# Four banks for the turned cache keys, and the samples' pieces of a step placed elsewhere among the links of two attention units

## The chip, the cores and the metric

One core of one Trainium2 chip. The metric is the time of one execution on the device, in microseconds (us); the median of several runs is compared.

## The reference

One decoder layer for two groups of requests: a prompt of 512 tokens, and 8 samples of 8 tokens each, which have a cache of 2048 keys and values per head. The stages are a token mixer (retention, and attention with three dilations), attention into a memory, and a mixture of experts. The change lies in the mixer's attention. For the prompt, and for the samples:

```
kpos, rel = ...                       # three patterns: (window, dilation) = (128,1), (512,4), (2048,16)
s = q . k * Dh**-0.5 - slope * (rel * dil);  s = where(valid, s, -inf)
m = max(s);  p = exp(s - m);  l = sum(p);  o = p . v / l
# samples: the keys and values are gathered from cache_win_k / cache_win_v (2048 rows each)
# the three patterns are merged by their softmax denominators
```

All arithmetic of this stage is in float32.

## The kernel before

The stages run one after the other with a barrier after some of them; `mix` is the attention stage, from about 253 to 477 us. It interleaves two kinds of work by an order that is written out by hand for each engine, and every hand-over is a semaphore.

**Units** `u` = 0 to 15 belong to the prompt: 4 blocks of 128 queries by 4 pairs of heads. Unit u has 128, 256, 384 or 512 key columns (units 0-3, 4-7, 8-11, 12-15). Its links are: `att_scores` (TensorE, L893, into banks 5 and 6), `att_maxima` (VectorE, L1125 adds a table, L1130 takes the maximum), `att_exps` (ScalarE, L1028), `att_recip` (VectorE, L1134), `att_norms` (ScalarE, L1035), `att_turn` (TensorE, L901), `att_store` (ScalarE, L1044), `att_values` (TensorE, L911) and `att_out` (VectorE, L1139), after which the next unit may start.

**Pieces** of sample n (0 to 7): `keys(n, part)` turns 10 chunks of 128 cache keys by a product with the identity (TensorE, L923, four a chunk), chunks 0 to 4 in part 0 and 5 to 9 in part 1. Even chunks go through bank 0 and are stored by VectorE (L1145), odd ones through bank 7 and are stored by ScalarE (L1050). `scores(n)` (L934, L938) writes banks 2, 3 and 4, `biased` (VectorE, L1154 to L1164) adds a table and takes the maximum, `exps` (ScalarE, L1058) the exponentials, `turn_probs` (TensorE, L946, L949) turns them through banks 2, 3 and 4, `store_probs` stores them (ScalarE L1064 to L1067, VectorE L1170). `products` (TensorE, L962) multiplies by the cache values into bank 1; `window_out` (VectorE, L1179) divides, `window_turn` (L968) turns and `window_store` (L1184) stores.

A **step** i (0 to 6) holds the units 2i+1 and 2i+2, the end of sample i's work and the start of sample i+1's. Around the steps stand unit 0 with sample 0's keys and scores, and at the end unit 15 with sample 7's probabilities and products.

**Loads.** SyncE (SP) issues the cache: keys and values have one buffer each, in two halves. Of each sample there are, for keys as for values, six DMAs of 256 KB with rows of 2 KB (the far part, L776) and one of 1024 KB (the near part, L778): five in half 0, one far and the near one in half 1. A key half is loaded again as soon as it is turned; values of sample b-1 come after both key halves of sample b, and after the products of sample b-2:

```
for b in range(1, NB):
    for half in range(2):
        sp.wait_ge(kt_done, (b - 1) * KC + (HC, KC)[half])
        win.load(sp, b, 0, half)
    if b > 1:
        sp.wait_ge(wpv_done, b - 1)
        for half in range(2):
            win.load(sp, b - 1, 1, half)
```

(`win.load(sp, b, is_v, half)`.) After sample 7's keys are turned, the rows of x are loaded again (L850, L851), then the last values, then the weights of the next stage (`w_o`, L152).

Of the kernel before, what the change touches and what calls it, by code (L numbers as in the profile page):

```python
# [41 lines left out]
P = 128  # L42
# [3 lines left out]
NB, LS = 8, 8  # L46
# [5 lines left out]
NP = H // 2  # L52
# [728 lines left out]
def mix(nc, m, a):  # L781
# [21 lines left out]
    HC = win.HALF  # L803
# [17 lines left out]
    hv = lambda ap, h=H: ap.rearrange("p (h d) -> p h d", h=h)  # L821
    UNITS = [(qb, q) for qb in range(SEQ // P) for q in range(NP)]
    NU = len(UNITS)
    KBANK, SBANK, MISC, ABANK = (0, 7), (2, 3, 4), 1, (5, 6)
    OUT_BANKS = (4, 5, 6, 7)
    far_half = lambda n: range(0, HC) if n == 0 else range(HC, KC)

    with nc.Block() as block:
# [32 lines left out]
        def _(pe):  # L861
# [34 lines left out]
            def att_turn(u):  # L896
                n = UNITS[u][0] + 1
                for e in range(2):
                    pe.wait_ge(nm_done, 2 * u + e + 1)
                    for j in range(n):  # L900
                        last = pe.transpose(m.bank[ABANK[e]][:, j * P:(j + 1) * P], pb[:, e, j * P:(j + 1) * P], m.ident[:, :])  # L901
                    last.then_inc(pt_done, 1)

            def att_values(u):

                qb, q = UNITS[u]
                pe.wait_ge(pt_ev, 2 * u + 2)
                for j in range(qb + 1):
                    for e in range(2):
                        h = 2 * q + e  # L910
                        last = pe.matmul(half(m.bank[ABANK[1]], e)[:, :P], z[VA][:, j, h * HD:(h + 1) * HD],  # L911
                                         pt[:, e, j * P:(j + 1) * P], start=(j == 0), stop=(j == qb),
                                         skip_group_check=True)
                last.then_inc(pv_done, 1)

            def keys(n, part):

                pe.wait_ge(win.k_in[part], (n + 1) * 16 * win.COUNT[part])
                for c in far_half(part):
                    if n * HC + c // 2:  # L920
                        pe.wait_ge(kt_ev[c % 2], n * HC + c // 2)
                    for q in range(NP):
                        last = pe.transpose(m.bank[KBANK[c % 2]][:, q * P:(q + 1) * P],  # L923
                                            win.k[part][:, c % HC, q * P:(q + 1) * P], m.ident[:, :])
                    last.then_inc(kt_done, 1)

            def scores(n):
                if n:
                    pe.wait_ge(wpt_ev, 4 * n)
                for j, (lo, k) in enumerate(((0, 512), (512, 512), (1024, TAIL))):  # L930
                    for par in range(2):
                        pe.wait_ge(kt_ev[par], n * HC + ((lo + k) // P + 1 - par) // 2)
                    for q in range(NP):
                        last = pe.matmul(m.bank[SBANK[j]][32 * q:32 * q + 32, :k], wq_all[:, n, q, :], kt[:, q, lo:lo + k],  # L934
                                         start=True, stop=True)
                    if j == 2:
                        for q in range(NP):
                            last = pe.matmul(m.bank[SBANK[2]][32 * q:32 * q + 32, k:k + NS], wq_all[:, n, q, :], ka_t[:, q, SEQ:T],  # L938
                                             start=True, stop=True)
                    last.then_inc(ws_done, 1)  # L940

            def turn_probs(n):

                pe.wait_ge(wex_done, n + 1)
                for c in range(KC):
                    last = pe.transpose(m.bank[SBANK[c // 4]][:, c % 4 * P:(c % 4 + 1) * P], wpb[:, c * P:(c + 1) * P], m.ident[:, :])  # L946
                    if c in (3, 7):
                        last.then_inc(wpt_done, 1)
                pe.transpose(m.bank[SBANK[2]][:NS, 2 * P:3 * P], wpb[:, KC * P:], m.ident[:, :]).then_inc(wpt_done, 1)  # L949

            def products(n):

                pe.wait_ge(wpt_ev, 4 * n + 4)
                if n:
                    pe.wait_ge(o_ev, 2 * n)
                for half_ in range(2):
                    pe.wait_ge(win.v_in[half_], (n + 1) * 16 * win.COUNT[half_])
                for c in range(KC + 1):
                    for q in range(NP):
                        v = win.v[c // HC][:, c % HC, q * P:(q + 1) * P] if c < KC else z[VA][:NS, NT - 1, q * P:(q + 1) * P]  # L960
                        p = wpt[:, c, 32 * q:32 * q + 32] if c < KC else wpt[:NS, KC, 32 * q:32 * q + 32]
                        last = pe.matmul(m.bank[MISC][32 * q:32 * q + 32, 0:P], p, v, start=(c == 0), stop=(c == KC),  # L962
                                         skip_group_check=True)
                last.then_inc(wpv_done, 1)

            def window_turn(n):
                pe.wait_ge(ow_done, n + 1)
                pe.transpose(m.bank[MISC][:, P:2 * P], ow[:], m.ident[:, :]).then_inc(ot_done, 1)  # L968
# [12 lines left out]
            for i in range(NB - 1):  # L981
                att_scores(2 * i + 1)
                keys(i + 1, 0)
                if i:
                    window_turn(i - 1)
                att_turn(2 * i + 1)
                turn_probs(i)
                att_values(2 * i + 1)
                att_scores(2 * i + 2)
                keys(i + 1, 1)  # L990
                scores(i + 1)
                att_turn(2 * i + 2)
                products(i)
                att_values(2 * i + 2)
            att_scores(NU - 1)
            window_turn(NB - 2)
            turn_probs(NB - 1)
            att_turn(NU - 1)
            att_values(NU - 1)
            products(NB - 1)  # L1000
            window_turn(NB - 1)

        @block.scalar
        def _(act):
# [16 lines left out]
            def att_exps(u):  # L1021
                n = (UNITS[u][0] + 1) * P
                for e in range(2):
                    act.wait_ge(mx_done, 2 * u + e + 1)
                    if u:
                        act.wait_ge(pt_done, 2 * u - 1 + e)
                    c = slice(2 * u + e, 2 * u + e + 1)
                    act.activation(pb[:, e, :n], sb[:, e, :n], ACT.Exp, bias=m.amx[:, c],  # L1028
                                   accum_out=m.asum[:, c]).then_inc(ex_done, 1)
# [16 lines left out]
            def store_key(n, c):  # L1046
                act.wait_ge(kt_done, n * KC + c + 1)
                if n:
                    act.wait_ge(ws_done, 3 * n)
                act.activation(kt[:, :, c * P:(c + 1) * P], m.bank[KBANK[1]][:].rearrange("p (q n) -> p q n", q=NP),  # L1050
                               ACT.Copy).then_inc(kt_ev[1], 1)

            def exps(n):
# [19 lines left out]
            att_norms(0)  # L1073
            att_store(0)
            for i in range(NB - 1):
                att_exps(2 * i + 1)
                for c in (1, 3):
                    store_key(i + 1, c)
                exps(i)
                att_norms(2 * i + 1)  # L1080
                att_store(2 * i + 1)
                store_probs(i)
                att_exps(2 * i + 2)
                for c in (5, 7, 9):
                    store_key(i + 1, c)
                att_norms(2 * i + 2)
                att_store(2 * i + 2)
            att_exps(NU - 1)
            exps(NB - 1)
            att_norms(NU - 1)  # L1090
            store_probs(NB - 1)
            att_store(NU - 1)
# [6 lines left out]
        def _(dve):  # L1099
# [41 lines left out]
            def store_key(n, c):  # L1141
                dve.wait_ge(kt_done, n * KC + c + 1)
                if n:
                    dve.wait_ge(ws_done, 3 * n)
                dve.tensor_copy(kt[:, :, c * P:(c + 1) * P], m.bank[KBANK[0]][:].rearrange("p (q n) -> p q n", q=NP)  # L1145
                                ).then_inc(kt_ev[0], 1)

            def biased(n):
# [47 lines left out]
            att_out(0)  # L1196
            for i in range(NB - 1):
                att_maxima(2 * i + 1)
                for c in (0, 2, 4):
                    store_key(i + 1, c)  # L1200
                if i:
                    window_store(i - 1)
                att_recip(2 * i + 1)
                store_probs(i)
                att_out(2 * i + 1)
                att_maxima(2 * i + 2)
                for c in (6, 8):
                    store_key(i + 1, c)
                att_recip(2 * i + 2)
                biased(i + 1)  # L1210
                window_out(i)
                att_out(2 * i + 2)
            att_maxima(NU - 1)
            window_store(NB - 2)
            att_recip(NU - 1)
            store_probs(NB - 1)
            att_out(NU - 1)
            window_out(NB - 1)
            window_store(NB - 1)


# [1288 lines left out]
```

## Time and profile before

| | |
|---|---|
| median of 3 runs | 1164.22 us (1159.87 to 1168.87) |
| the profiled execution | 1166.59 us, its span 1164.8 us |
| TensorE busy | 907.8 us, 78% |
| VectorE, ScalarE busy | 530.1 us (46%), 356.8 us (31%) |
| `mix` | about 253 to 477 us |
| granted TensorE clock, mean | 0.896 |

Busy times are sums over the whole span. TensorE matmuls overlap with their weight loads (PEld). A granted clock of 1.00 is 2.4 GHz, one of 0.50 is 1.2 GHz; a mean in between is a stretch with parts at each.

### The profile page before, as it was taken

To read this page: it belongs to the slowest core of one execution; us is meant where nothing else is said; L and a number is where in the kernel's file an instruction comes from. 1 tells how busy PE (TensorE), PEld (TensorE's weight loads), DVE (VectorE), ACT (ScalarE), POOL (GpSimd) and SP (SyncE) were. 2 spreads that over 40 slices of the span, in tenths; PEclk is the share of its full clock that TensorE was granted. 3 is DMA by queue.
4 is the path that set the end of the run, shared out by engine and by line. 5 is a ranking of instruction groups with operands and counts; after the bars stand their busy time and mean duration, and the time that the engine had idled before them with its cause. 6 is when DMAs were issued, how large, how long until landed. Compare 5 with 4: busy or idle time off the path is not lost. (4 is left out here: it accounts for less than half of the span.)

```text
span 1164.8 us, 14355 instructions
## 1 busy us (share of the span) xinstructions
PE 907.8 (78%) x5702; PEld 640.0 (55%) x5702; DVE 530.1 (46%) x873; ACT 356.8 (31%) x641; POOL 121.0 (10%) x144
## 2 busy tenths in 40 slices
PE   2989999985787776796969868769553998887790
PEld 2877888873554554685858756558452443332230
DVE  3456556734455444334545655533144343322324
ACT  4533322322444444425355424332300010000010
POOL 1100006530000000000201300000101111111100
PEclk9999999997999888797979979989755999988995
DMA  7022221448777664622460135471283899999957
GB/s 252 2 72 73 73 92 43 143 126 269 226 227 210 198 194 158 228 73 72 145 217 4 69 110 217 181 291 70 66 365 145 328 422 420 421 420 420 421 242 259
DMA packets 80135, 231.87 MB, mean 199 GB/s; under 512 B 23104, under 2 KB 23744, under 8 KB 65600
## 3 DMA queue, kind: packets, MB, share of 16 engines
q1 hardware_dynamic: 68784, 219.61, 52.2%
q0 software_dynamic: 4608, 9.45, 2.1%
q10 hardware_dynamic: 6672, 1.85, 0.7%
q8 instruction: 47, 0.77, 0.3%
q14 instruction: 24, 0.20, 0.1%
HBM read 219.47 MB, written 18.74 MB: 205 GB/s over the span
## 5 line engine op out<-in xcount | busy, mean ns | idle before, releaser
L2090 PE MATMUL bank<-gate_up,slot_rows_t 128*64 128x512 f32 x512 | 126.3, 650 | 27.4 <-DMA gate_up<-w_exp_up 25.5
L2090 PEld LDWEIGHTS bank<-gate_up,slot_rows_t 128*64 128x64 f32 x512 | 41.8, 150 | 109.8 <-issue 76.3
L358 PE MATMUL bank<-in_wh,in_hth 128*128 128x512 f32 x224 | 90.8, 405 | 3.1 <-DVE in_wl L302 3.1
L359 PE MATMUL bank<-in_wl,in_hth 128*128 128x512 f32 x224 | 89.0, 397 | 0.0
L360 PE MATMUL bank<-in_wh,in_htl 128*128 128x512 f32 x224 | 89.0, 397 | 0.0
L2297 DVE TENSOR_TENSOR slot_rows_t<-bank,g_moe 128x512 f32<-128x512 f32 x32 | 20.7, 687 | 149.5 <-PE bank L2084 149.5
L923 PE MATMUL bank<-ident,k_half 128*128 128x128 f32 x320 | 52.4, 308 | 34.5 <-ACT window_k_t L1050 17.0
L923 PEld LDWEIGHTS bank<-ident,k_half 128*128 128x128 f32 x320 | 38.7, 155 | 50.3 <-ACT window_k_t L1050 21.9
L2104 PE MATMUL bank<-down,hidden_t 128*64 128x512 f32 x256 | 58.5, 597 | 8.4 <-issue 7.3
L2250 ACT ACTIVATE swish<-bank 128x256 f32<-128x256 f32 x16 | 6.2, 385 | 178.6 <-PE bank L2090 178.6
L358 PEld LDWEIGHTS bank<-in_wh,in_hth 128*128 128x128 f32 x224 | 43.1, 193 | 12.8 <-issue 3.5
L360 PEld LDWEIGHTS bank<-in_wh,in_htl 128*128 128x128 f32 x224 | 43.1, 192 | 9.4
L359 PEld LDWEIGHTS bank<-in_wl,in_hth 128*128 128x128 f32 x224 | 43.1, 192 | 8.7
L302 DVE TENSOR_TENSOR in_wl<-in_w,in_wh 128x1024 fp32r<-128x1024 f32 x28 | 32.4, 1220 | 22.0 <-ACT in_wh L235 22.0
L1145 DVE COPY window_k_t<-bank 128x512 f32<-128x512 f32 x40 | 27.5, 688 | 31.5 <-PE bank L923 31.5
L1028 ACT ACTIVATE probs<-scored,att_max 128x128 f32<-128x128 f32 (+3 forms) x32 | 17.7, 553 | 73.1 <-DVE att_max L1130 73.1
L208 POOL TENSOR_SCALAR stat<-stat 128x1 f32<-128x1 f32 (+1 forms) x12 | 3.0, 248 | 355.4 <-ACT mem_normed L224 286.9
L2104 PEld LDWEIGHTS bank<-down,hidden_t 128*64 128x64 f32 x256 | 20.2, 136 | 35.6 <-issue 35.6
L447 ACT ACTIVATE z<-bank 128x512 f32<-128x512 f32 (+1 forms) x35 | 20.4, 588 | 57.3 <-PE bank L360 47.7
L235 ACT ACTIVATE in_wh<-in_w 128x1024 fp32r<-128x1024 f32 x28 | 27.3, 1045 | 22.4 <-DMA in_w<-w_in 22.4
L2074 POOL DMA_INDIRECT slot_rows<-moe_rows_dram,slot_token x16 | 16.5, 1031 | 162.4 <-PE bank L2084 111.6
L358 PE MATMUL bank<-back_wh,back_hth 128*128 128x512 f32 x64 | 25.8, 403 | 9.1 <-DVE back_wl L302 9.1
(377 smaller groups left out, 2017.0 us busy)
## 6 DMA issues: line engine op xcount, KB each, us to landing
gate_up<-w_exp_gate SPq DMA_DIRECT2D x32, 1024.0 KB, 21.5
gate_up<-w_exp_up SPq DMA_DIRECT2D x32, 1024.0 KB, 24.2
down<-w_exp_down SPq DMA_DIRECT2D x32, 1024.0 KB, 23.5
in_w<-w_in SPq DMA_DIRECT2D x7, 2048.0 KB, 8.4
k_half<-cache_win_k SPq DMA_DIRECT2D x48, 256.0 KB, 7.2
v_half<-cache_win_v SPq DMA_DIRECT2D x48, 256.0 KB, 4.6
k_half<-cache_win_k SPq DMA_DIRECT2D x8, 1024.0 KB, 5.6
v_half<-cache_win_v SPq DMA_DIRECT2D x8, 1024.0 KB, 8.2
```

Of the source, the lines that this page charges most:

```text
L235: act.activation(wh[b % 2][:, part(i)], w[b % 2][:, part(i)], ACT.Copy).then_inc(wh_done, 1)
L302: dve.tensor_tensor(wl[b % 2][:, part(i)], w[b % 2][:, part(i)], wh[b % 2][:, part(i)].bitcast(F32), ALU.subtract).then_inc(wl_done, 1)
L358: pe.matmul(o, hi, wh[b % 2][:, c, :], start=(c == 0), stop=False)
L359: pe.matmul(o, hi, wl[b % 2][:, c, :], start=False, stop=False)
L360: last = pe.matmul(o, lo, wh[b % 2][:, c, :], start=False, stop=(c == C8 - 1))
L447: return act.activation(z[ZB[b]][:rows(t), t, :], bank[:rows(t), :], ACT.Copy)
L923: last = pe.transpose(m.bank[KBANK[c % 2]][:, q * P:(q + 1) * P], win.k[part][:, c % HC, q * P:(q + 1) * P], m.ident[:, :])
L1028: act.activation(pb[:, e, :n], sb[:, e, :n], ACT.Exp, bias=m.amx[:, c], accum_out=m.asum[:, c]).then_inc(ex_done, 1)
L1145: dve.tensor_copy(kt[:, :, c * P:(c + 1) * P], m.bank[KBANK[0]][:].rearrange("p (q n) -> p q n", q=NP)).then_inc(kt_ev[0], 1)
L2090: last = pe.matmul(bank[64 * h:64 * h + 64, :], B.xt[k % 2][:, c, 64 * h:64 * h + 64], B.gu[k % 3][h][:, :, c, :], start=(c == 0), stop=(c ...
L2104: last = pe.matmul(m.bank[4 + j][64 * h:64 * h + 64, :], B.hidt[n % 2][:, k, 64 * h:64 * h + 64], B.dn[n % 3][h][:, k, 512 * j:512 * j + 5 ...
L2297: dve.tensor_tensor(B.xt[k % 2][:, 4 * j:4 * j + 4, :], four(m.bank[j][:]), over(m.g_moe[:, 4 * j:4 * j + 4], P), ALU.mult).then_inc(xt_ev, 1)
```

## The change

- The turned keys go through four banks, 0, 7, 2 and 3: chunk c uses `KEY_BANK[c]`. Banks 2 and 3 are also those of the samples' scores and turned probabilities. `keys` waits for the store that used the bank before, for the biasing (chunks 2, 3) and for the stored probabilities (chunks 6, 7).
- `scores` waits for four stores of each parity before its first two parts, `turn_probs` for the stores of chunks 2 and 3 of the next sample.
- The order: `turn_probs(i)` and `products(i)` move into the first unit of step i, on either side of `att_turn`; `window_turn(i)` comes in the second unit of the same step. On ScalarE `exps(i)` comes first in the step and `store_probs(i)` before `att_store`. VectorE's pieces move with them. SP's order stays as it is.

```diff
-    KBANK, SBANK, MISC, ABANK = (0, 7), (2, 3, 4), 1, (5, 6)
+    SBANK, MISC, ABANK = (2, 3, 4), 1, (5, 6)
+    KEY_BANK = (0, 7, 2, 3, 0, 7, 2, 3, 0, 7)
...
                 for c in far_half(part):
-                    if n * HC + c // 2:
-                        pe.wait_ge(kt_ev[c % 2], n * HC + c // 2)
+                    stored = n * HC + (c // 2 - 1 if c >= 4 else 0)
+                    if stored:
+                        pe.wait_ge(kt_ev[c % 2], stored)
+                    if n and c in (2, 3):
+                        pe.wait_ge(wsb_done, 4 * n)
+                    if n and c in (6, 7):
+                        pe.wait_ge(wpt_ev, 4 * n)
                     for q in range(NP):
-                        last = pe.transpose(m.bank[KBANK[c % 2]][:, q * P:(q + 1) * P],
+                        last = pe.transpose(m.bank[KEY_BANK[c]][:, q * P:(q + 1) * P],
...
                     for par in range(2):
-                        pe.wait_ge(kt_ev[par], n * HC + ((lo + k) // P + 1 - par) // 2)
+                        pe.wait_ge(kt_ev[par], n * HC + (4 if j < 2 else HC))
...
                 pe.wait_ge(wex_done, n + 1)
+                if n + 1 < NB:
+                    for par in range(2):
+                        pe.wait_ge(kt_ev[par], (n + 1) * HC + 2)
...
             for i in range(NB - 1):
                 att_scores(2 * i + 1)
                 keys(i + 1, 0)
-                if i:
-                    window_turn(i - 1)
+                turn_probs(i)
                 att_turn(2 * i + 1)
-                turn_probs(i)
+                products(i)
                 att_values(2 * i + 1)
                 att_scores(2 * i + 2)
                 keys(i + 1, 1)
                 scores(i + 1)
                 att_turn(2 * i + 2)
-                products(i)
+                window_turn(i)
                 att_values(2 * i + 2)
             att_scores(NU - 1)
-            window_turn(NB - 2)
             turn_probs(NB - 1)
             att_turn(NU - 1)
+            products(NB - 1)
             att_values(NU - 1)
-            products(NB - 1)
             window_turn(NB - 1)
...
             for i in range(NB - 1):
+                exps(i)
                 att_exps(2 * i + 1)
                 for c in (1, 3):
                     store_key(i + 1, c)
-                exps(i)
                 att_norms(2 * i + 1)
+                store_probs(i)
                 att_store(2 * i + 1)
-                store_probs(i)
                 att_exps(2 * i + 2)
...
+            exps(NB - 1)
             att_exps(NU - 1)
-            exps(NB - 1)
...
                 att_maxima(2 * i + 1)
-                for c in (0, 2, 4):
+                for c in (0, 2):
                     store_key(i + 1, c)
+                att_recip(2 * i + 1)
+                store_key(i + 1, 4)
                 if i:
                     window_store(i - 1)
-                att_recip(2 * i + 1)
                 store_probs(i)
                 att_out(2 * i + 1)
                 att_maxima(2 * i + 2)
+                window_out(i)
                 for c in (6, 8):
                     store_key(i + 1, c)
                 att_recip(2 * i + 2)
                 biased(i + 1)
-                window_out(i)
                 att_out(2 * i + 2)
...
             store_probs(NB - 1)
+            window_out(NB - 1)
             att_out(NU - 1)
-            window_out(NB - 1)
             window_store(NB - 1)
```

## Rows read from the trace of the kernel before

**Rows 1.** Windows of steps 0, 1, 3, 4, 6: us, busy, clock, DMA share, GB/s.
```profile
282.98:304.99 22.01, 16.66 (x191) 11.75 (x191) 10.37 (x25) 9.32 (x26) 0.00 (x0) 0.84 0.58 177
304.99:327.03 22.04, 16.91 (x198) 11.85 (x198) 11.16 (x27) 9.96 (x26) 0.00 (x0) 0.92 0.77 239
...
350.23:374.91 24.68, 18.35 (x211) 11.88 (x211) 12.23 (x27) 11.24 (x26) 0.00 (x0) 0.93 0.72 214
374.91:402.29 27.38, 20.42 (x217) 13.88 (x217) 12.77 (x27) 11.80 (x26) 0.00 (x0) 0.88 0.64 193
...
430.63:460.74 30.11, 21.79 (x228) 14.53 (x228) 13.84 (x27) 12.96 (x26) 0.00 (x0) 0.89 0.53 166
```
**Rows 2.** Waits in `mix`: who waited for whom, us in total, times, longest.
```profile
PE bank L923 <- ACT window_k_t L1050: 17.0, 14, 3.0
PE bank L923 <- DVE window_k_t L1145: 15.2, 10, 6.5
```
**Rows 3.** Timeline, second unit of step 3 (384 columns): start, length, instructions [idle before].
```profile
359.98 0.92 PE L893 MATMUL bank<-ka_t,qa_t 64*128 64x384 f32 x4 [0.39 <-DVE ht L1139]
...
363.65 0.58 ACT L1050 ACTIVATE window_k_t<-bank 128x512 f32<-128x512 f32 x1
364.28 1.09 PE L923 MATMUL bank<-ident,k_half 128*128 128x128 f32 x8 [2.36 <-ACT window_k_t L1050]
...
365.62 1.12 PE L923 MATMUL bank<-ident,k_half 128*128 128x128 f32 x4 [0.25 <-ACT window_k_t L1050]
...
370.95 1.55 DVE L1164 TENSOR_REDUCE win_stat<-window_scored 128x1 f32<-128x1344 f32 x1
...
370.96 2.39 PE L962 MATMUL bank<-v_half,window_probs_t 128*32 128x128 f32 x80
...
374.91 0.92 PE L893 MATMUL bank<-ka_t,qa_t 64*128 64x384 f32 x4 [0.40 <-DVE ht L1139]
```
**Rows 4.** Timeline, first unit of step 4 (384 columns).
```profile
378.45 2.10 PE L923 MATMUL bank<-ident,k_half 128*128 128x128 f32 x12 [1.60 <-DVE window_k_t L1145]
...
380.40 1.40 ACT L1058 ACTIVATE window_probs<-window_scored,win_stat 128x1344 f32<-128x1344 f32 x1
...
382.49 1.51 PE L901 MATMUL bank<-ident,probs 128*128 128x128 f32 x6 [1.83 <-ACT probs L1035]
...
387.43 0.92 PE L893 MATMUL bank<-ka_t,qa_t 64*128 64x384 f32 x4 [0.39 <-DVE ht L1139]
```
**Rows 5.** Timeline, second units of step 0 (128 columns) and 6 (512).
```profile
294.14 0.49 PE L893 MATMUL bank<-ka_t,qa_t 64*128 64x128 f32 x4 [0.39 <-DVE ht L1139]
...
444.62 1.13 PE L893 MATMUL bank<-ka_t,qa_t 64*128 64x512 f32 x4 [0.40 <-DVE ht L1139]
...
449.75 1.09 PE L923 MATMUL bank<-ident,k_half 128*128 128x128 f32 x8 [2.98 <-ACT window_k_t L1050]
```
**Rows 6.** Timeline of the SP queue: the DMAs' issue.
```profile
373.77 3.75 SPq L776 DMA_DIRECT2D v_half<-cache_win_v  x6
377.56 0.59 SPq L778 DMA_DIRECT2D v_half<-cache_win_v  x1
380.58 3.11 SPq L776 DMA_DIRECT2D k_half<-cache_win_k  x5
```
**Rows 7.** Landing: V issued at 373.77, then keys at 380.58.
```profile
DMA to landing us min/median/max: 3.5/4.7/7.8
...
DMA to landing us min/median/max: 5.5/6.1/6.4
```
**Rows 8.** Windows while far pieces, then while a near piece is moved.
```profile
351.00:357.00 6.00, 3.08 (x22) 2.13 (x22) 3.80 (x10) 4.17 (x10) 0.00 (x0) 1.00 0.98 264
369.20:371.70 2.50, 2.50 (x58) 1.74 (x51) 2.14 (x5) 0.87 (x2) 0.00 (x0) 1.00 0.95 387
```
**Rows 9.** Timeline, the end of `mix`.
```profile
452.24 1.76 SPq L850 DMA_DIRECT2D x<-x_prompt  x4
...
463.63 0.59 SPq L778 DMA_DIRECT2D v_half<-cache_win_v  x1
...
476.46 0.41 DVE L1184 COPY ht<-bank 64x32 f32<-64x32 f32 x2 [0.42 <-PE bank L968]
```

More of the change, by code:

```diff
@@ L1049, in store_key @@
                     act.wait_ge(ws_done, 3 * n)
-                act.activation(kt[:, :, c * P:(c + 1) * P], m.bank[KBANK[1]][:].rearrange("p (q n) -> p q n", q=NP),
+                act.activation(kt[:, :, c * P:(c + 1) * P], m.bank[KEY_BANK[c]][:].rearrange("p (q n) -> p q n", q=NP),
                                ACT.Copy).then_inc(kt_ev[1], 1)
@@ L1144, in store_key @@
                     dve.wait_ge(ws_done, 3 * n)
-                dve.tensor_copy(kt[:, :, c * P:(c + 1) * P], m.bank[KBANK[0]][:].rearrange("p (q n) -> p q n", q=NP)
+                dve.tensor_copy(kt[:, :, c * P:(c + 1) * P], m.bank[KEY_BANK[c]][:].rearrange("p (q n) -> p q n", q=NP)
                                 ).then_inc(kt_ev[0], 1)
```

## The prediction

> **What bounds the kernel now.** I read the windows first, then the waits, then one step in the timeline, then the SP queue. The diff touches `mix` alone, which runs from about 253 to 477 us. Its seven middle steps take 22.0 to 30.1 us each (the two not shown lie between their neighbours), with TensorE busy for 76% of the first and 72% of the last, and the DMA engines for 53 to 77% [rows 1]. No resource is full, so a step is a chain of links: scores, maxima, exponentials, turning, storing. TensorE stands idle 32 us in all before the turns of the cache keys, because two banks alternate between four writers [rows 2]. In the second unit of step 3, TensorE has written both key banks and waits 2.36 us, because ScalarE takes bank 7 away only after the two exponentials of the unit, at 363.65. The scores follow, and the samples' products (370.96) stand between them and the next unit at 374.91 [rows 3]. The first unit of a step has the same idle, and the samples' exponential (1.40 us, 380.40) stands between the key stores and the unit's own norms, so that the unit's turn comes at 382.49 [rows 4]. After `mix` everything waits for its last instruction, so I let a gain there reach the end in full: later stages begin with a barrier, and the later loads hang on them.
>
> **Four banks, second unit (keys 5 to 9).** Chunks 5, 6, 7, 8 now wait for no store of their own part: 5 uses bank 7 (chunk 1, stored a unit ago), 6 and 7 the scores' banks, 8 bank 0. Only the ninth waits for chunk 5's store. Chunks 7 and 8 started at 364.28 and chunk 9 came two bank turns later, at 365.62. Now chunk 9 starts where chunk 7 did, 364.28, and ends 0.65 us on (eight turns take 1.09): 4.95 us after the unit's first instruction at 359.98, where it was 365.62 + 1.12, or 6.75 (the clock was low there). The gain is 1.8 us before the scores, 1.3 of it in the order alone [rows 3]. At 512 columns the same wait ends 5.13 us after the start [rows 5], 0.83 later than at 384; by the same slope I take 3.5 for 256 and 2.7 for 128. The scores' new wait for four stores of each parity costs nothing: chunk 7's store, second in ScalarE's queue, ends within 0.1 us of chunk 9's turn.
>
> **Products moved to the first unit.** They leave the second unit, where they and the values took 3.95 us from 370.96 to 374.91 [rows 3]. The samples' reduce (370.95 plus 1.55) still has to end before `att_out`, so 2.0 us are gained, not 2.7. Together: 14.9 us becomes 14.9 - 1.8 - 2.0 = 11.1 at 384 columns.
>
> **First unit.** It takes the products (2.7 us). It loses the wait before chunk 2 (1.60 us) and the samples' exponential between stores and norms (1.40 us) [rows 4], the latter now under VectorE's maxima. The probabilities' turn now fills the time in which TensorE waited for the norms. It waits for the stores of chunks 2 and 3, behind which the unit's own turn queues: ScalarE ends chunk 3 two stores of 0.6 us after the exponentials (which end 363.65 - 359.98 = 3.7 after the unit's start), at 4.9. By eight turns in 1.09 us [rows 3] the samples' 11 take 1.5 and the unit's six 0.8 (stores beside them), so the products begin at 7.3 and the unit ends at 11.3, where it was 12.5: 1.2 gained. New waits on the scores' biasing and on the stored probabilities are met a unit before.
>
> **What is late next: the values' load.** This is the term I think decides. `products(i+1)` needs V(i+1). SP's order is untouched: keys(i+2) half 1 after the ninth chunk of `keys(i+1, 1)`, then V(i+1). Before, the use came a full step after the issue; now it comes in the next first unit. The gate "products(i) done" is free now, so V is issued 1.25 us after the ninth chunk: two issues of half 1 at 0.6 us, then six of V in 3.75 and the near one [rows 6]. V alone took from 373.77 to 377.56 + 7.8 = 385.4, or 11.6 us, [rows 6, 7]. So the time T from the last key turn to V landed is 1.25 + 11.6 = 12.9 if half 1 costs nothing. Half 1 is 1.31 MB, 3.4 us at 387 GB/s [rows 8]; if V stands behind all of it, T is 15.2. A count of bytes gives a third value: V and the next half 0 took from 373.77 to 383.1 + 6.4 = 389.5, so 15.7 us [rows 6, 7]; with four far pieces (1.05 MB at 264 GB/s, 4.0 us) replaced by a near one (1.05 MB at 387, 2.7 us) [rows 8], 14.4. I take 14.5, because both transfers keep the engines busy and the bytes must be paid.
>
> The links alone would want V at: 11.1 - 4.95 = 6.2 to the end of the second unit, plus 7.3, so 13.5 us after the last key turn at 384 columns; less at narrow ones (about 10 at 128 and 256), 15 at 512. So V comes last in the narrow steps by 3 to 4 us, at 384 by 1, at 512 hardly. The far pieces, with rows of 2 KB, ran at 264 GB/s with the engines 98% busy, the near one at 387 [rows 8]. The Trainium skill, "DMA: Bandwidth & Descriptors", Specifications, has line rate from 512 B upward (fabric ceiling 435 GB/s); by that rule T would be an estimated 11.1 us (3.9 MB at 435, and the page's 2 us ahead), and V would be on time from 384 columns on. The trace differs: the far pieces stayed at 61% of it.
>
> **The sum.** From V landed to the next second unit's start are 3.95 us (products, values, `att_out`), from there to the ninth chunk 3.35, 4.15, 4.95 or 5.8 us (128 to 512 columns). A cycle between the starts of second units is thus 22.6 us where the second unit has 256 columns, 23.4 at 384, 24.2 at 512. Now: second unit of step 0 starts at 294.14, that of step 6 at 444.62 [rows 5]. New:
> - step 0: the products make its first unit 1.7 longer (keys come late there, the clock is low): 295.8. Ninth chunk 299.15, plus 14.5 and 3.95: second unit of step 1 at 317.6, which is 2.7 later than now.
> - steps 1 to 5: 2 x 22.6 + 2 x 23.4 + 24.2 = 116.2, so the second unit of step 6 starts at 433.8. Gain 10.8.
> - end: now 444.62 to 476.87, 32.25 us [rows 5, 9]. New: 5.8 to the ninth chunk; then x (issued at 452.24, right behind it) precedes V(7): x is 2.2 MB, 5.7 us at 387 GB/s, so V(7) lands about 5.7 + 11.6 = 17.3 after the chunk (now its last piece is only issued at 463.63, 11.4 after); products 2.7, values and last turn 1.8: 27.6. Gain 4.6.
> Together 15.4 us at an undisturbed clock.
>
> **TensorE's clock.** In steps of 22 to 25 us the mean granted clock is 0.84 to 0.93, in the wide ones 0.88 [rows 1]: 3 to 7 us of a step are spent at 1.2 GHz, and half of that, 1.5 to 3.3, is lost. These spells follow idle stretches: after the 1.83 us before 382.49 six turns take 1.51 us [rows 4] where they would take 0.8. Idle before V is of that kind, and products and values (3.6 us) are what comes after it, on the path. Bounds per cycle are 0 and 1.7 us; I take 1.0, as the low spell catches a part of them, over seven cycles: 7 us. Forecast gain 15.4 - 7 = 8.4. The profiled run is 1166.59 us (span 1164.8 and 1.8 around it) against a median of 1164.22; the gain taken from the median gives **1156 us** (in a profile, a span of 1156.4).
>
> **Rivals.**
> - A, the forecast: V's load bounds steps 1 to 5. T from 13.5 to 15.2 and clock losses of 4 to 10 us give 1148 to 1163. Chance 0.62.
> - B, V is on time (T under 12.9, or half 1 and V share the engines well): the links alone bound. Units of 8.6 to 12.5 us each from 295.8 on end `mix` 31 us earlier; less 4 for the clock, 27: 1137 us. For it: the DMA engines are busy under 80% of every step. Against: those engines are full while V is in flight. Chance 0.14.
> - C, slower: the same chain with more on it (half 1 wholly ahead, and the next half 0 beside). The next half 0 is issued (3.1 us, five pieces) while the end of V is in flight, and takes from it: T = 15.2 + 1.1 = 16.3. That is 1.8 us in each of six cycles and 1 at the end, 11.8; and every V wait turns the clock down for the full 1.7 in seven cycles, 12. Sum: -15.4 + 11.8 + 12 = +8.4: 1173 us. It decides from the point where T and the clock's loss together exceed 16.7 us. Against: SP issues half 0 a good 9 us after V's first piece. Chance 0.07.
> - D, it doesn't do what it says: the idle before the keys only moves before the products, one for one, and the end of `mix` stays within 3 us. It needs T near 15.5 and most of the clock's loss. 1164 us. Chance 0.17.
>
> **How the numbers follow.** Faster by more than 1% is under 1152.6, about what a measurement of this kernel can tell from no change. B is there whole but for its edge (0.13), and a third of A (0.21): 0.34. Slower by over 1%, above 1175.9: part of C, 0.04. Within: 0.62. The range takes in A and D and reaches toward both others: 1143 to 1169; it leaves out most of B and of C.
>
> **What the profile after would show.** The keys' idle falls from 32 us to under 15. TensorE shows a DMA `v_half` wait, or an unnamed idle, before the products of steps 1 to 5: 3 to 4 us in the narrow ones, 1 at 384 columns. Steps 1 and 2 take 21 to 23 us, no better than now, steps 4 to 6 about 24. The SP queue issues V right behind half 1. If the products start with no wait, B holds. What would make me wrong: T off by more than 1.5 us, since it counts six times; a low clock in other places than now; and anything after `mix` that does not move with it.

## The result, and the profile after

The changed kernel is slower: a median of 1177.83 us (17 runs) against 1167.04 (17 runs) for the kernel before, ratio 1.0097 with a 95% interval of 1.0076 to 1.0117. The profiled execution took 1179.86 us with a span of 1178.1. `mix` ends at 488.17 where it ended at 476.87 [rows 9], 11.3 us later; what follows it took 2 us more, which was not followed.

The windows of steps 1 to 6, which answer to rows 1 (columns as there):

```profile
304.44:328.66 24.22, 16.23 (x199) 12.38 (x199) 10.88 (x27) 9.46 (x27) 0.00 (x0) 0.93 0.74 215
328.66:356.07 27.41, 17.36 (x205) 13.04 (x205) 11.32 (x27) 10.15 (x27) 0.00 (x0) 0.88 0.66 193
356.07:381.52 25.45, 17.49 (x211) 12.98 (x211) 11.96 (x27) 10.97 (x27) 0.00 (x0) 0.93 0.71 207
381.52:411.75 30.23, 18.82 (x217) 13.93 (x217) 12.49 (x27) 11.31 (x27) 0.00 (x0) 0.89 0.61 176
411.75:445.01 33.26, 21.35 (x223) 14.62 (x223) 13.02 (x27) 12.48 (x27) 0.00 (x0) 0.85 0.62 178
445.01:471.80 26.79, 21.25 (x228) 14.69 (x228) 13.65 (x27) 12.88 (x27) 0.00 (x0) 0.87 0.49 161
```

Step 0 (281.07 to 304.44) took 23.4 us, 1.4 more than before. Steps 1, 2, 4 and 5 grew by 2 to 5 us, step 3 by 1, and only step 6, the last, is shorter (26.8 in place of 30.1) [rows 1]. The waits in `mix` say why (engine, line, what it waited for: us, times, longest):

```profile
PE bank L971 <- DMA v_half<-cache_win_v: 34.0, 6, 7.2
...
PE bank L929 <- ACT window_k_t L1057: 9.2, 7, 2.1
...
PE bank L929 <- DVE window_k_t L1152: 8.7, 6, 5.6
```

The idle before the key turns fell from 32 us to 18 [rows 2], as meant. In its place TensorE waits 34 us for the values. The timeline of steps 3 and 4, TensorE and the SP queue (SPq) together:

```profile
375.76 0.66 PE L929 MATMUL bank<-ident,k_half 128*128 128x128 f32 x4 [1.49 <-ACT window_k_t L1057]
...
377.66 4.24 SPq L776 DMA_DIRECT2D v_half<-cache_win_v  x6
...
381.94 0.59 SPq L778 DMA_DIRECT2D v_half<-cache_win_v  x1
...
385.75 3.11 SPq L776 DMA_DIRECT2D k_half<-cache_win_k  x5
...
395.64 4.49 PE L971 MATMUL bank<-v_half,window_probs_t 128*32 128x128 f32 x80 [7.20 <-DMA v_half<-cache_win_v]
```

The last key chunk is turned at 376.42. Half 1 and then V are issued behind it, the next sample's half 0 is issued at 385.75, while V is still on its way, and V's near piece, issued at 381.94, lands 13.6 us later:

```profile
DMA to landing us min/median/max: 13.6/13.6/13.6
```

That is T = 19.1 us from the end of the last key turn to the landing of V. The products then take 4.49 us where they took 2.39 [rows 3]: the windows (us, busy, granted clock, DMA share, GB/s) show TensorE at 1.2 GHz during the idle and in the products behind it.

```profile
393.00:395.00 2.00, 0.00 (x0) 0.54 1.05 247
...
396.00:397.00 1.00, 1.00 (x28) 0.50 0.17 57
```

T in each step of the kernels below, and whether an instruction-fetch transfer (queue q8 of the DMA view) ran within 5 us after that turn (*). The 5 us fit these traces; the expectation for the last of them, written before it was taken, has 4:

| kernel | step 0 | 1 | 2 | 3 | 4 | 5 |
|---|---|---|---|---|---|---|
| changed | 14.8 | 17.5* | 15.1 | 19.1* | 18.8* | 15.7 |
| changed, second trace | 14.6 | 17.1* | 14.6 | 19.9* | 19.3* | 14.3 |
| order only | 14.7 | 18.4* | 14.8 | 18.9* | 19.2* | 15.8 |
| next keys held back | 14.4 | 15.6* | 14.5 | 18.9* | 16.7* | 14.5 |
| turns while waiting | 14.3 | 20.3* | 19.2* | 19.4* | 18.7* | 16.1* |
| program shifted | 17.2 | 17.1* | 20.4* | 15.2 | 19.0* | 18.0* |

### The profile page after: what moved, and what is told of

Same layout as the page of the kernel before. It is cut to its first block and busy times, and to the rows that moved or that the text cites. A ratio compares the mean times of both kernels' runs of the same rounds, so it can differ in the third digit from the quotient of the medians.

```text
span 1178.1 us, 14390 instructions
## 1 busy us (share of the span) xinstructions
PE 907.6 (77%) x5702; PEld 644.4 (55%) x5702; DVE 528.1 (45%) x873; ACT 353.6 (30%) x641; POOL 120.9 (10%) x144
## 5 line engine op out<-in xcount | busy, mean ns | idle before, releaser
L929 PE MATMUL bank<-ident,k_half 128*128 128x128 f32 x320 | 45.1, 295 | 22.6 <-ACT window_k_t L1057 9.2
L971 PE MATMUL bank<-v_half,window_probs_t 128*32 128x128 f32 x640 | 29.9, 368 | 34.4 <-DMA v_half<-cache_win_v 34.0
L358 PEld LDWEIGHTS bank<-in_wh,in_hth 128*128 128x128 f32 x224 | 43.2, 193 | 12.9 <-issue 3.5
L971 PEld LDWEIGHTS bank<-v_half,window_probs_t 128*32 128x32 f32 x640 | 27.5, 152 | 36.3 <-issue 35.6
L447 ACT ACTIVATE z<-bank 128x512 f32<-128x512 f32 (+1 forms) x35 | 20.4, 588 | 55.6 <-PE bank L360 45.9
L1146 DVE COPY ht<-bank 128x128 f32<-128x128 f32 x16 | 4.6, 289 | 68.4 <-PE bank L912 68.2
## 6 DMA issues: line engine op xcount, KB each, us to landing
gate_up<-w_exp_up SPq DMA_DIRECT2D x32, 1024.0 KB, 24.7
```

The lines of the kernel that those rows point to most:

```text
L358: pe.matmul(o, hi, wh[b % 2][:, c, :], start=(c == 0), stop=False)
L929: last = pe.transpose(m.bank[KEY_BANK[c]][:, q * P:(q + 1) * P], win.k[part][:, c % HC, q * P:(q + 1) * P], m.ident[:, :])
```

## The experiments

Times are medians beside runs of the kernel before on the same chip (1163.0 to 1164.6), with the ratio's interval.

**Values first.** SyncE's order alone changes:

```diff
 for b in range(1, NB):
+    sp.wait_ge(kt_done, (b - 1) * KC + HC)
+    win.load(sp, b, 0, 0)
+    if b > 1:
+        sp.wait_ge(wpv_done, b - 1)
+        for half in range(2):
+            win.load(sp, b - 1, 1, half)
+    sp.wait_ge(kt_done, b * KC)
+    win.load(sp, b, 0, 1)
-    (both key halves, then the values)
+(the last values likewise ahead of x)
```

> The changed kernel, with one change in SyncE's order: sample b-1's values are issued before the second key half of sample b (as soon as the products that free their buffer are done), and the last values before the rows of x. Theory V (the values' load is the late link: 34 us of TensorE waits and the low clock behind them): the waits for v_half fall under 5 us, the links alone set the steps, and the time falls to 1135 to 1147 us, 20 to 32 under the kernel before. Rival L (the new order of the links is itself the slower one, and the wait only moves): no faster than the kernel before, 1165 to 1175.

Measured: 1131.29 us, ratio 0.9731 (0.9697 to 0.9765), the fastest of all and 4 us under the range that I expected. There is no wait for `v_half`. Step 3 shows the products at 2.39 us:

```profile
336.85 0.70 PE L895 MATMUL bank<-ka_t,qa_t 64*128 64x256 f32 x4 [0.74 <-DVE ht L1147]
...
342.93 2.39 PE L972 MATMUL bank<-v_half,window_probs_t 128*32 128x128 f32 x80 [0.19 <-ACT window_probs_t L1075]
...
356.72 0.92 PE L895 MATMUL bank<-ka_t,qa_t 64*128 64x384 f32 x4 [0.40 <-DVE ht L1147]
```

Step 3 takes 356.72 - 336.85 = 19.9 us, where it took 24.7 before and 25.5 in the changed kernel. Theory V stands, L falls: the order of the links is good, and the load in the wrong place took all that it gained.

**No value loads.** The changed kernel, with the products of all samples made from sample 0's values, so the seven other loads are left out and the samples' outputs are not the layer's.

> The changed kernel with the values of sample 0 used for all samples: the loads of the other seven (18 MB) are left out, and so is the wait for them. Theory V: the links alone remain, 1134 to 1144 us. Rival L: 1165 to 1178 us, since the links are the bound. It also bounds from below what any earlier issue of the values can give.

Measured: 1134.43 us, 0.9754 (0.9701 to 0.9807); span 1131.7 beside 1127.0 of values first, with unit 15 starting at 427.25 beside 426.62. So values first hides the loads whole: leaving them out brings nothing more in the steps.

**Banks only, order only.** The parts of the diff by themselves: `KEY_BANK` and its waits with all pieces in the old order; and the new order with two banks.

> Four banks, with every piece in the order of the kernel before. Theory V: the products keep their place a step behind the issue of the values, so no wait for v_half; the ninth key chunk comes 1.3 to 1.8 us earlier in seven second units, so 1155 to 1159 us, 8 to 12 under the kernel before. Rival L (the banks help nothing, since ScalarE's exponentials hold the keys anyway): within 3 us of the kernel before.

Measured: 1144.07 us, 0.9862 (0.9808 to 0.9916): faster by 20 us, about twice what I expected. By the traces (1141.3 beside 1164.8 us of span) the seven second units are 10.0 us shorter in sum, as expected, and unit 0 and the seven first units 4 us, which I had not counted. Of the rest, 3.6 us lie ahead of unit 0 and 5.8 after `mix`, where the banks change nothing. The changed kernel's own two traces start unit 0 at 261.86 and 259.62, so part of it is how executions differ; why the median moved by 20 us and not by 14 is open.

> The order of the changed kernel with the two banks of the kernel before. Theory V: the values' chain runs from the last key turn, which comes 1.3 to 2 us later in each unit with two banks, so the chain is longer by that in six cycles: 1184 to 1192 us, v_half waits as in the changed kernel. Rival L: if the borrowed banks are what costs, this is the faster one of the two: 1165 us or less.

Measured: 1187.27 us, 1.021 (1.0166 to 1.0254), as theory V has it. Set against the changed kernel, the banks are worth 9 us by the medians, 12 by the ratios, even in the chain through the load.

**Order and values first, with two banks.**

> The changed order with the values issued ahead of the second key half, as in the fastest kernel so far, but with the two key banks of the kernel before. It prices the banks where the values are not the bound: the key turns come 1.3 to 2 us later in each of 14 units, so 18 to 24 us slower than that kernel (1131): 1149 to 1155, still faster than the kernel before, by the order alone. If the order alone is worth nothing, 1164.

Measured: 1151.38 us, 0.9887 (0.9842 to 0.9932), as expected.

**SyncE's order alone, and with the banks**, on the old order of the pieces:

> The kernel before with nothing but SyncE's new order. There the products come a full step after the issue of their values, and no wait on v_half was seen: within 4 us of the kernel before. Rival: the earlier end of the last loads alone brings some of the gain, 1155 or less.

> Four banks and SyncE's new order, with the pieces of TensorE, VectorE and ScalarE in the order of the kernel before; the last of the eight combinations. With SyncE's order alone the second key half, which then waits in line behind the values and so behind the products, came 4.3 us late in seven steps. With four banks the key turns reach it sooner, so the wait grows by what the banks gained, and most of their 20 us is lost: 1164 to 1175 us. If the late half is hidden by the faster key turns instead, about 1144, as with the banks alone.

Measured: 1178.21 us, 1.0117 (1.0062 to 1.0172), and 1173.24 us, 1.0092 (1.0059 to 1.0124). My expectation for the first was a miss, and its rival too; the second, written after the first had been read, came as expected. In the old order the values' gate is products(b-2), late in the second unit; the second key half now stands in SP's line behind that gate, and is the late transfer in seven steps. The wait in the first of them:

```profile
PE bank L924 <- DMA k_half<-cache_win_k: 22.9, 7, 4.3
```

The eight combinations together (us against the kernel before, in each one's own comparison):

| | SP's order as before | values first |
|---|---|---|
| old order, two banks | 0 | +15 |
| old order, four banks | -20 | +10 |
| new order, two banks | +23 | -12 |
| new order, four banks | **+11** (the change) | **-33** |

**What T is made of.** Values ahead of half 1: behind the same gate as in the changed kernel (the last key turn), but first, and so issued 1.2 us earlier:

```diff
+    sp.wait_ge(kt_done, b * KC)
+    (V(b-1), then half 1 of the keys)
-    (half 1 of the keys, then V(b-1))
```

> The changed kernel, where the values are issued at the same moment as before (after the last key turn) but ahead of the second key half. If the bytes of that half ahead of them are paid in the values' time (theory V's count), the time from the last key turn to the values landed falls by 2 to 4 us a step: 1160 to 1168 us. If the two share the engines and end together, nothing changes: 1175 to 1180.

Measured: 1142.66 us, 0.9812 (0.9759 to 0.9864), 35 us under the changed kernel, where I expected 10 to 18. V lands 12.5 to 13.5 us after the last key turns of steps 0 to 5, and the products behind them start at 12.7 to 13.6. Five of these six sets waited, 0.7 to 2.9 us, the sixth did not, and five ran in 2.39 us (one took 4.06):

```profile
376.48 2.39 PE L972 MATMUL bank<-v_half,window_probs_t 128*32 128x128 f32 x80 [0.67 <-DMA v_half<-cache_win_v]
```

So with half 1 ahead of it V came 2.1 to 2.3 us later in the undisturbed steps (14.8, 15.1 and 15.7 against 12.5, 12.9 and 13.5), 1.2 of it by the later issue, and 4.4 to 6.5 later in steps 1, 3 and 4. The 2 to 4 us that I expected a step hold for the first kind alone. And a fetch near the turn is not enough to delay V: here too one ran 2.4 to 3.4 us after the turn in steps 1, 3 and 4, SP took 4.5 us in two of them for V's six far pieces in place of 3.8, and V was on time (13.1, 12.6 and 13.2).

**Next keys held back.** SyncE waits for V(b-2) to have landed before it issues half 0 of sample b.

```diff
 for b in range(1, NB):
+    if b > 2:
+        sp.wait_ge(win.v_in[1], (b - 1) * 16 * win.COUNT[1])
```

> The changed kernel, where SyncE waits for the values to have landed before it issues the next sample's first key half. If that half takes bandwidth from the end of the values' load (rival C of the prediction), the time from the last key turn to the values landed falls from 17.2 us on average to 15 or less in every step, and the time by 5 x 2 = 10 us and some of the clock, to 1162 to 1170. If the first key half stands in line behind the values, nothing changes: 1178 us, or slower if the keys then come late.

Measured: 1167.78 us, 1.0036 (1.0015 to 1.0056), 10 us under the changed kernel, in the range that I gave for rival C's mechanism. By the table the undisturbed steps hardly gain (14.4 to 14.5, beside 14.8, 15.1 and 15.7 in one trace of the changed kernel and 14.6, 14.6 and 14.3 in the other). Of the disturbed ones steps 1 and 4 gain about 2 us, and step 3 stays at 18.9. My expectation of 15 or less in every step was wrong.

**The changed kernel again; the program shifted.** The table's pattern repeats in a second trace, so single interleavings of transfers don't explain it. The shift adds 36 turns of the identity in an idle stretch of TensorE at the start of the stage:

```diff
+            for _ in range(36):
+                pe.transpose(m.bank[MISC][:, 2 * P:3 * P], m.ident[:, :], m.ident[:, :])
             keys(0, 0)
```

> The changed kernel once more, for a second trace. If the time from the last key turn of a step to the values landed differs between steps by a property of the data's place, it repeats (14.9, 17.6, 15.2, 19.2 and 19.0 us in steps 0 to 4 of the first trace); if it is how the transfers in flight happen to interleave, it changes by some us in single steps, with the mean near 17.

> The changed kernel with 36 extra turns of the identity (results unused) in an idle stretch of TensorE at the start of the stage, where it waits 6.5 us for a table; nothing else. In four traces of this order each step with an instruction-fetch transfer (queue q8) within 4 us after its last key turn has its values landed 17 to 20 us after that turn, and each without one at 14.5 to 15.2. Theory F (the fetch in the middle of the load is the lost time): the fetches of steps 1, 3 and 4 move, since they go by the place in the program; steps with none there land at 14.5 to 15.2, and with none in all the time falls by 10 to 13 us, to 1165 to 1168; for as many disturbed steps as now it stays at 1178. Rival (the place of the samples' data in memory, or the step's width, makes steps 1, 3 and 4 slow): those three stay at 17 to 20 us wherever the fetches are, and the time at 1178.

Measured: 1176.87 us for the second trace's one run. Shifted: 1182.97 us, 1.0157 (1.011 to 1.0204). The DMA view of the changed kernel, from the last key turn of step 3 on, over 4 us, has the fetch (packets, MB, share of the 16 engines):

```profile
q8 instruction: 1, 0.02, 1.8%
```

In the shifted kernel step 3 has none within 5 us, and V lands 15.2 us after the turn; the fetch of step 2 now falls at 2.5 us, and T goes from 15.1 to 20.4. The SP queue, step 2 and then step 3:

```profile
351.26 4.89 SPq L776 DMA_DIRECT2D v_half<-cache_win_v  x6
356.20 0.59 SPq L778 DMA_DIRECT2D v_half<-cache_win_v  x1
...
382.58 3.81 SPq L776 DMA_DIRECT2D v_half<-cache_win_v  x6
386.44 0.59 SPq L778 DMA_DIRECT2D v_half<-cache_win_v  x1
```

So the slow steps go with the fetch, not with the sample or the width: of 36 steps in six traces, the 21 with one are at 15.6 to 20.4 us, the 15 without at 14.3 to 15.8, but for step 0 of this kernel (17.2). That step had a fetch 13 us after the turn, and the two at 15.7 and 15.8 had one 12 us after it; the other 12 steps, with none before 13.8 us, are at 14.3 to 15.2. The time is longer, since four steps are disturbed in place of three and step 0 is slow as well. What stays open is the size: the fetch is one packet that takes about 1.2 us (1.8% of 16 engines over 4 us), and V lands 1 to 5.5 us later. A disturbed step also shows SP slower in issuing (4.0 to 5.4 us for six pieces in place of 3.8), but with V first that cost nothing. What half 1 in front of V adds to a fetch was not tested further.

**Turns while waiting.** 32 turns of the identity before TensorE waits for the values, in products 1 to 7, to keep its clock up.

> The changed kernel with 32 extra turns of the identity (4.4 us at 2.4 GHz, results unused) before TensorE waits for the values in seven products. Theory V with a clock term: the wait is idle anyway, so the turns cost little, and the products behind them run in 2.4 us in place of 4.1 to 4.5: 4 to 9 us faster than the changed kernel, 1169 to 1174. Rival: the clock's loss lies elsewhere, or the turns reach beyond the wait: 1178 us or more.

Measured: 1184.81 us, 1.0182 (1.0149 to 1.0216), a miss: the fetches fall elsewhere in the longer program, and five steps are disturbed in place of three. The time says nothing of the clock, but single waits do. In step 1 the turns filled the wait up to 0.64 us, and the products ran in 2.39 us where they took 4.06; behind the last load, with 0.20 us left idle, in 2.39 where they took 3.89. Where V came so late that 3.2 to 5.7 us of idle were left, they still took 3.80 to 4.50:

```profile
310.81 2.39 PE L974 MATMUL bank<-v_half,window_probs_t 128*32 128x128 f32 x80 [0.64 <-DMA v_half<-cache_win_v]
...
367.49 4.49 PE L974 MATMUL bank<-v_half,window_probs_t 128*32 128x128 f32 x80 [4.66 <-DMA v_half<-cache_win_v]
```

So it is the idle time before the products that costs their clock, and not the load that lands then.

## Why the prediction was wrong

The forecast was 1156 us, a gain; the kernel became slower, 1177.83. The steps that failed are two terms of the sum: T, put at 14.5 us for every step, and the clock's loss, put at 1.0 us a cycle. By the prediction's own steps:

- **What is late next** was right: V's load behind half 1 bounds steps 0 to 4, and values first shows that it alone turned the gain around.
- **T, the term that failed.** I took 14.5 us for every step. It was 14.8, 17.5, 15.1, 19.1 and 18.8: 12.8 us more over five cycles. The count of bytes fits the undisturbed steps (14.3 to 15.8); the three others each had a fetch of instructions near the turn, and in two of these holding back the next key half took 2 us off. The 11.6 us that I read as V alone [rows 6, 7] had that next half beside it already: it was issued at 380.58, and V landed at 385.4. Nothing in my sum had a place for a disturbed load. I also used "T off by more than 1.5 us, since it counts six times" only as a warning, and not as the width of the range.
- **The clock.** 1.0 us a cycle, 7 in all, was too little. The products of steps 1 to 5 and the last took 4.06, 4.32, 3.81, 4.49, 4.50 and 3.89 us in place of 2.39: 10.7 us, 1.8 for each of six waits and up to 2.1. My upper bound of 1.7 was worked out wrongly: products and values of 3.6 us would take 7.2 at half the clock, and so lose up to 3.6. The loss is a cost of the wait: values first has 2.39 in all but the last set.
- **The links** in the widest units: from the last turn of step 5 to the products took 16.7 us, 1.0 of it after V had landed, where I had 14.5: 2.2 us.
- Together 12.8 + 0.3 (the last load: 17.6 where I had 17.3) + 10.7 + 2.2 = 26.0 us on top of -15.4, so +10.6; `mix` was 11.3 us longer. The start of its second units went from 296.21 to 458.68, where I had 295.8 and 433.8.
- **Four banks**: right in mechanism. The idle before the key turns fell to 18 us (I had under 15), and the last key turn ended 5.0 us after the unit's start at 384 columns (376.42 - 371.45), where I had 4.95.
- **Rival C** came nearest, 1173 us with T at 16.3 and 12 us for the clock (measured: T 16.8 on average over steps 0 to 5, clock 10.7), in part by the right means: holding the next key half back took 2 us off two disturbed steps and hardly anything off the others. The 16.7 us at which I had it decide follows from no sum; the gain of 15.4 would be used up at 15.4. Its argument against, that the half is issued 9 us after V's first piece, was no argument: V was still in flight. **Rival B** was right of the links: they alone give 1131 to 1134, where I had 1137. By the line rate of the Trainium skill ("DMA: Bandwidth & Descriptors", Specifications) T would be an estimated 11.1 us (with the 2 us ahead that the page's section "Anatomy of one DMA" fits for transfers issued by GpSimd; these are issued by SyncE); no step came under 14.3, and even with V first in line none under 12.5.
- **What the profile would show**: steps 1 and 2 at 21 to 23 us were 24.2 and 27.4, steps 4 to 6 at about 24 were 30.2, 33.3 and 26.8.

## What to carry to other kernels

When a consumer moves earlier, move the issue of its data with it: the queue's written order is part of the schedule. With two banks each of the two moves alone made this kernel slower (+23 and +15 us) where both together gave -12; with four banks, which alone gave -20, they came to +11 and +10 alone and -33 together. When a load becomes the late link, its time is a distribution and counts once a cycle: take the bound with everything in flight, and the low clock behind each wait, rather than the middle of the clean cases.

## What the runs showed of the hardware

- Transfers that fetch instructions stand in the DMA view beside the kernel's own. One of 16 KB within 5 us of the last key turn went with a landing of V at 15.6 to 20.4 us in place of 14.3 to 15.8, and when the program was shifted the slow step moved with it (step 2 from 15.1 to 20.4, step 3 from 19.1 to 15.2). Why so much is open.
- With half 1 first and no fetch near, V lands 14.3 to 15.8 us after the last turn; with V first, 12.5 to 13.5, fetch or no fetch.
- Behind 34 us of waits for data the products took 10.7 us more, at a granted clock of 0.50 for up to 4.4 us. Where turns of the identity had left 0.64 or 0.20 us of the wait idle, they took 2.39 us as at full speed.
